# Attention steps: the score passes of a pair issued ahead of the reciprocal of the pair before it

## The diff under test

At the first half of each step, VectorE now issues the score passes of pair n (add_bias, for each head of the pair) first and the reciprocals of pair n-1 after them. Nothing else changes; the semaphores that each piece waits for and raises stay the same.

```diff
                 def step(tile):
                     for n, h in at[tile]:
                         if h == 0:
-                            if 1 <= n < len(pairs) + 1:
-                                reciprocals(n - 1)
                             if n < len(pairs):
                                 for k in range(len(pairs[n])):
                                     add_bias(n, k)
+                            if 1 <= n < len(pairs) + 1:
+                                reciprocals(n - 1)
                             continue
```

## The program it belongs to

```python
s = jnp.einsum('bqgrd,bngd->bgrqn', qc, k_cmp) - slopes[:, :, None, None] * d_cmp.astype(F32)
p_cmp = masked_softmax(s, d_cmp >= 0)
o_cmp = jnp.einsum('bgrqn,bngd->bqgrd', p_cmp, v_cmp)
...
s = jnp.einsum('bqgrd,bgqsd->bgrqs', qc, kg) - slopes[None, :, :, None, None] * d_sel[:, :, None].astype(F32)
p = masked_softmax(s, valid_sel[:, :, None])
o_sel = jnp.einsum('bgrqs,bgqsd->bqgrd', p, vg)
...
p = masked_softmax(s, valid_win)
o_win = jnp.einsum('bgrqs,bsgd->bqgrd', p, vwc)
o = gc[..., 0:1] * o_cmp + gc[..., 1:2] * o_sel + gc[..., 2:3] * o_win
```

## Baseline

| | |
|---|---|
| median of 3 runs | 2209.45 us (2207.42 to 2216.3) |
| profiled execution, its time | 2207.42 us |
| profiled execution, its span | 2205.7 us |
| TensorE busy | 2155.5 us (98%) |
| VectorE busy | 1358.9 us (62%) |
| ScalarE busy | 1082.0 us (49%) |
| GpSimd busy | 241.3 us (11%) |
| granted TensorE clock, 1170 to 1324 us (attention of layer 1) | 0.95 |
| TensorE busy in that stretch of 154.0 us | 148.47 us |

### Its profile

One profiled execution on the slowest core, in us unless ns is written; L12 is line 12 of the kernel. 1 busy time (PEld: TensorE's weight loads), 2 busy tenths in 40 slices (PEclk: granted clock), 3 DMA queues, 4 the chain that ended last, 5 costly groups with the idle time before them and its releaser, 6 DMA issues. The chain is left out here.

```text
span 2205.7 us, 34314 instructions
## 1 busy us (share of the span) xinstructions
PE 2155.5 (98%) x11619; PEld 1800.2 (82%) x11619; DVE 1358.9 (62%) x2087; ACT 1082.0 (49%) x1639; POOL 241.3 (11%) x395
## 2 busy tenths in 40 slices
PE   8999999999999999999989999999999999999998
PEld 6777888888888888888767776888888888888886
DVE  7655577676767654446765555576767666664444
ACT  6765464444444444345455655454444444444343
POOL 3351000000000000003004443000000000000000
PEclk9999999999999999999999999999999999999999
DMA  6434545556565665554562222545565655565553
GB/s 208 144 124 171 190 155 179 200 178 194 172 201 180 195 207 189 190 190 154 193 223 75 82 79 94 188 157 193 172 201 179 194 186 186 186 210 189 191 190 125
DMA packets 107196, 381.14 MB, mean 173 GB/s; under 512 B 14115, under 2 KB 14579, under 8 KB 106483
## 3 DMA queue, kind: packets, MB, share of 16 engines
q1 hardware_dynamic: 104962, 373.69, 51.2%
q10 hardware_dynamic: 2160, 6.46, 0.8%
HBM read 377.97 MB, written 2.14 MB: 172 GB/s over the span
## 5 line engine op out<-in xcount | busy, mean ns | idle before, releaser
L541 PE MATMUL set<-hs,whi 128*128 128x512 f32 x3584 | 1208.6, 400 | 18.9 <-DVE wlo L1302 7.3
L1302 DVE TENSOR_TENSOR wlo<-raw,whi 128x1024 fp32r<-128x1024 f32 x704 | 860.3, 1232 | 562.0 <-ACT whi L935 560.4
L935 ACT ACTIVATE whi<-raw 128x1024 fp32r<-128x1024 f32 x704 | 738.7, 1057 | 762.2 <-PE set L545 407.7
L545 PE MATMUL set<-hs,wlo 128*128 128x256 f32 x3584 | 851.3, 281 | 0.0
L545 PEld LDWEIGHTS set<-hs,wlo 128*128 128x128 f32 x3584 | 669.5, 189 | 77.6
L541 PEld LDWEIGHTS set<-hs,whi 128*128 128x128 f32 x3584 | 617.3, 189 | 114.8 <-issue 15.8
L609 PE MATMUL set<-whi,hid 128*128 128x512 f32 x1408 | 386.2, 395 | 0.0
L609 PEld LDWEIGHTS set<-whi,hid 128*128 128x128 f32 x1408 | 265.0, 188 | 62.5 <-DVE wlo L1302 0.6
L609 PE MATMUL set<-wlo,hid 128*128 128x512 f32 x704 | 222.0, 395 | 0.0
L609 PEld LDWEIGHTS set<-wlo,hid 128*128 128x128 f32 x704 | 132.6, 188 | 31.0
L609 PE MATMUL set<-whi,os 128*128 128x512 f32 x512 | 146.3, 400 | 0.0
(11 more groups left out here) (180 smaller groups left out, 1180.7 us busy)
## 6 DMA issues: line engine op xcount, KB each, us to landing
raw<-in_stream SPq DMA_DIRECT2D x704, 512.0 KB, 3.4
gain_rows<-rows ACTq DMA_DIRECT2D x4, 1024.0 KB, 4.9
xT<-in_x SPq DMA_DIRECT2D x8, 256.0 KB, 8.1
out_y<-out_f SPq DMA_DIRECT2D x3, 512.0 KB, 2.7
bo_rows<-rows ACTq DMA_DIRECT2D x1, 1024.0 KB, 8.0
wg_raw<-in_w_gates ACTq DMA_DIRECT2D x1, 768.0 KB, 4.4
out_y<-out_f SPq DMA_DIRECT2D x2, 256.0 KB, 2.5
w2k_sb<-in_w ACTq DMA_DIRECT2D x2, 128.0 KB, 7.4
```

Source lines behind the costliest of these rows:

```text
L541: return mm(sets[set_of(u)][:, t, 0:2 * w], whi[:, slot, cols], r, start=first, stop=final)
L545: return mm(sets[set_of(u)][:, t, w:2 * w], wlo[:, slot, cols], r[:, 0:w], start=False, stop=False)
L935: A(whi[:, slot, :], raw[:, slot, :], ACT.Copy).then_inc(hi_ready, 1)
L1302: V.tensor_tensor(wlo[:, slot, :], raw[:, slot, :], whi[:, slot, :].bitcast(F32), ALU.subtract).then_inc(lo_ready, 1)
```

## Expected

TensorE was taken to bound the kernel, busy 2155.5 of 2205.7 us. Four groups losing 3.4 us each gave 14 us, less about 3 us in existing waits and 2 us gained: +9 us, so 2218.5 us, range 2208 to 2229.

## Measured

The edit cost 0.67% of the run time.

The kernel takes 2227.11 us after the change (median of 6 runs, 2221.42 to 2231.96) against 2212.28 us before (6 runs): 14.8 us more, a ratio of 1.0067 with a 95% interval of 1.0044 to 1.0090. It is slower by 0.7%: little, but clear of the noise.

The account below looks back on a forecast made before the run.

Parts of the forecast that it names:

- Direction and mechanism: Attention stages: GpSimd normalizes later, behind score passes and reciprocal, so TensorE's transposition waits; +9 us, slower at chance 0.44.
- Layer 0 unchanged, because its pairs are further apart: Layer 0's attention: pairs of heads lie further apart than in layer 1, so nothing changes there.
- Nothing for the compressed step: Layer 1's compressed step: the forecast's sum held only pairs of heads and gave this step no term.
- The heads of layer 1: Layer 1's transpositions: 3.4 us lost per group of heads, 14 us in four groups, before 3 us and 2 us off.
- the early pair: Tight pair in each layer 1 group: reciprocal plus first head, 1.5 to 2 us, all lost; taken as 1.7 us.
- 3 us that fall into waits which TensorE had anyway: Layer 1: about 3 us of the 14 us loss falls into waits TensorE has anyway.
- The late pair: Layer 1 pair with transposition at 1255.17: 0 to 0.6 us lost; seven others per group taken at 0.25 us.
- A gain of 2 us from earlier score passes: Layer 1: passes no longer wait for earlier exponentials; about 7 pairs gain some 0.3 us each, 2 us at most.
- The split beside GpSimd's scaling: Late pair in layer 1: GpSimd normalizes beside a VectorE split that stretched it to 3.03 us.
- The other side: Attention: ScalarE, getting scores sooner, had held transpositions up; later normalization stays hidden but for early pairs; about 2207 us.

## Afterwards

### Why the prediction came out as it did

The main cause of the 14.8 us is that VectorE's reciprocal now waits behind the next pair's score passes, so that GpSimd normalizes the softmax probabilities later, and TensorE's transposition of them waits where it follows soon after those scores. With VectorE's old order and GpSimd alone made to wait for the next pair's score passes, the kernel lost 11.4 us, and layer 1's transpositions of the heads grew by 9.3 us against 9.0 us after the change. With the new order, but GpSimd's scaling in layer 1 freed of VectorE's reciprocal (which was left out), these transpositions were back at their old time and the loss fell to 6.9 us. With one more step between scores and transposition, the new order was 9.2 us faster than the old, not slower.

Point by point:

- **Direction and mechanism.** The forecast was a reciprocal behind the score passes, GpSimd later by that, and TensorE waiting at the transposition: 2218.5 us with a range of 2208 to 2229, about 9 us over the 2209.45 us known then. The time was 2227.11 us, 14.8 us over the 2212.28 us of the kernel before by then. The mechanism was right; the size was 5.8 us too small. Two terms that the forecast had put at nothing make up the difference: 2.7 us in layer 0 and 3.2 us in the compressed step.
- **Layer 0 unchanged, because its pairs are further apart.** This step was wrong. Transpositions there grew by 2.7 us net, all of the growth at the first pair of a group. VectorE now waits for the next pair's score products before it takes the reciprocal, so what counts is the time from those scores to the transposition, and not how early the reciprocal could have been taken. From scores to transposition 4.8 us were needed; the first pair had 3.8 us and its transposition waited 0.89 us, and the next had 4.9 us and lost nothing.
- **Nothing for the compressed step.** The sum took seven late pairs and an early one in each group of heads, and left out that the compressed step's own normalization on VectorE moves behind the passes of the first pair as well. It cost 3.2 us in four groups, and with the late GpSimd alone, which leaves this step as it was, it cost nothing.
- **The heads of layer 1.** The forecast took 1.7 us for the early pair and seven others at 0.25 us: 14 us in the four groups, less 3 us that fall into waits which TensorE had anyway and 2 us gained by earlier score passes, 9 us net. They grew by 9.0 us, but that this fits so well is partly luck. The first pairs cost 7.5 us (forecast 6.8), the others 3.8 us (forecast 7), as most of them had time left and lost nothing; 2.3 us fell into earlier waits. The late pair on which the 0.25 us rested did wait, for 0.20 us, yet in three of the four groups such a pair was the only one of the seven that grew by more than about 0.1 us.
- **A gain of 2 us from earlier score passes.** It did not show: with early passes and no late scaling, layer 1's transpositions of the heads were 0.6 us faster in all. VectorE waited 71.0 us for score products; the passes cannot start before them.
- **The split beside GpSimd's scaling.** It was counted as lengthening the scaling, and does: 2.73 us against 1.95 us without it. Holding the split back until the first head was scaled halved the growth of these transpositions (4.3 us), but the time stayed at 14.5 us over before; later VectorE work showed as waits at the output products.
- **The other side, that the later normalization stays hidden but for the early pairs.** It did not bring the time down to about 2207 us, though most of the loss does lie in the early pairs: TensorE's weight loads for the transpositions waited 17.5 us for GpSimd in layer 1, from 2.0 us.

### What to carry to other kernels

When an in-order engine serves two stages of a pipeline, the piece whose input is already there belongs ahead of the piece that must wait for new input: swapped, the ready piece inherits the other's wait, and everything behind it comes at the earliest a fixed time after that input. Before such a swap, work out that time along the chain to the engine that sets the end, and compare it with the time that each step leaves. Look at the tightest step of every stage, the first after a start above all: here the first pairs of a group and the compressed step carried most of the loss, and most others lost nothing. And the verdict belongs to the schedule: with one step more until the result is due, the same swap gained 9.2 us, though both orders with that step stayed slower than the kernel before (by 14.9 and 5.7 us).

### What the hardware showed beside it

A VectorE split of 128x1024 elements from two SBUF tensors lengthened four GpSimd scalings beside it from 1.95 to 2.73 us, all of it in the first of the four: 1.22 us in place of 0.45, ending 0.3 us after the split. And runs of one kernel differed with the clock that TensorE was granted: after the change 2221.42 us at a mean of 0.993 and 2231.96 us at 0.987, so single profiles of two kernels are better compared matmul by matmul, outside the stretches at the lower clock, than by their spans.
